# Expert loop shifted by one step, token rows of the next expert loaded from device memory

### Which function is being tuned?

```python
def moe_swiglu(h, w_router, w_gate_up, w_down):
    t = h.reshape(B * S, D)                      # 256 x 1024
    logits = (t @ w_router).astype(F32)
    top_v, top_i = lax.top_k(logits, TOP_K_EXPERTS)      # 2 of 8
    gates = jax.nn.softmax(top_v, axis=-1)
    combine = jnp.sum(jax.nn.one_hot(top_i, N_EXPERTS, dtype=F32) * gates[..., None], axis=1)
    out = jnp.zeros_like(t)
    for e in range(N_EXPERTS):
        out = out + combine[:, e:e + 1].astype(t.dtype) * swiglu(t, w_gate_up[e], w_down[e])
    return out.reshape(B, S, D)

def swiglu(h, w_gate_up, w_down):
    gt, up = jnp.split(h @ w_gate_up, 2, axis=-1)        # 1024 x 7168
    return (jax.nn.silu(gt) * up) @ w_down               # 3584 x 1024

def reference(x, ...):
    h = h + even_mixer(rms_norm(h, e_norm1), ...)        # forgetting attention and gated delta rule
    h = h + swiglu(rms_norm(h, e_norm2), ...)            # 2816 wide
    h = h + odd_mixer(rms_norm(h, o_norm1), ...)         # block attention
    h = h + moe_swiglu(rms_norm(h, o_norm2), o_router, o_exp_w_gate_up, o_exp_w_down)
    return h
```

### What was edited?

The four gate and up chunks of an expert's first step are taken out of the expert's body: a prologue does them for expert 0, and from then on each expert's body ends with the first gate and up step of the next expert, and after it the last down step of its own. Only expert 0's tokens are still gathered by the permutation. For the others, ScalarE scales the normed rows once into `hs_rows`, VectorE computes a destination for each token and choice (`spots`), GpSimd writes the rows there with four indirect DMAs into `x_rows` in device memory (zeroed earlier, with one more block of rows for what is not to be kept), and the queue loads the 128 rows of the next expert as one transfer of 512 KB, which TensorE transposes in eight pieces during the last own gate and up step. The transposition of an activation now stands after the first chunk of the following step. In the prologue and at the end of a body, gate and up write the same pair of banks as step 1 does. The gate arithmetic moves from before expert 0 into the last expert. x_hi and x_lo are released by halves.

```diff
+C_ROW = C_IO8 + 8
+NCONST = C_ROW + 4
...
+    c[:, C_ROW:C_ROW + 4] = (NE + 1) * P + row + P * np.arange(4)[None, :]
...
         xT_hi = x_hi[:, :].rearrange("p (k t) -> p k t", k=KC)
...
+        hs_rows = area(4864, NT, DM)
         perm = area(3072, NT, P)
...
+            def first_loads(base):
+
+                for c, (up, k) in enumerate(((0, 0), (0, 1), (1, 0), (1, 1))):
+                    load(base + c, gu(0, 0, up, k), base + c)
+
+            def expert_loads(e, base, final):
+
+                c = 4
+                for j in range(1, ES + 1):
+                    srcs = []
+                    if j < ES:
+                        srcs += [gu(e, j, up, k) for up in range(2) for k in range(2)]
+                    elif not final:
+                        srcs += [gu(e + 1, 0, up, k) for up in range(2) for k in range(2)]
+                    srcs += [dn(e, j - 1, k) for k in range(2)]
                     for src in srcs:
                         load(base + c, src, e * PER_E + (base + c))
-                        if c == 12:
+                        if c == 16:
                             save_rows(e, base)
+                        if c == 26 and not final:
+                            load_rows(e, base)
                         c += 1
 
...
+            def load_rows(e, base):
+
+                p = (base - N_MOE) // (NE * PER_E)
+                sp.wait_ge(S["g_ps"], e + (p * NE + 1))
+                sp.wait_ge(S["x_put"], 16 * 2 * NT * (p + 1))
+                sp.dma_start(x_sb[:, :], x_rows[bass.ds(e * P + P, P), :]).then_inc(S["x_sb_in"], 16)
...
+            first_loads(N_MOE)
+            with sp.Fori(0, NE - 1) as e:
+                expert_loads(e, N_MOE, False)
+            expert_loads(NE - 1, N_MOE, True)
...
+            gp.memset(gain[:, BLK:DM], 0.0).then_inc(S["x_zero"], 1)
+            gp.wait_ge(S["x_zero"], 1)
+            for half in range(2):
+                gp.dma_start(x_rows[0:(NE + 1) * P, half * BLK:(half + 1) * BLK].rearrange("(b p) d -> p b d", p=P),
+                             gain[:, BLK:DM].unsqueeze(1).to_broadcast([P, NE + 1, BLK])).then_inc(S["x_zeroed"], 16)
...
+            gp.wait_ge(S["x_zeroed"], 32)
...
+            def put_rows(p):
+
+                gp.wait_ge(S["spot_done"], p + 1)
+                gp.wait_ge(S["rows_scaled"], NT)
+                if p == 1:
+                    gp.wait_ge(S["x_sb_in"], 16 * (NE - 1))
+                for i in range(2 * NT):
+                    gp.indirect_dma_start(x_rows[:, :], bass.IndirectOffsetOnAxis(ap=spot[:, i:i + 1], axis=0),
+                                          hs_rows[:, i % NT, :], None).then_inc(S["x_put"], 16)
...
+            put_rows(0)
...
+            def turn_x(n, acts):
+
+                pe.wait_ge(S["x_sb_in"], n)
+                pe.wait_ge(S["act_done"], acts)
+                for kc in range(KC):
+                    m = pe.transpose(bank[1 + 2 * (kc // 4)][:, (kc % 4) * P:(kc % 4 + 1) * P],
+                                     x_sb[:, kc * P:(kc + 1) * P], ident)
+                m.then_inc(S["g_ps"], 1)
...
-            def experts(p, e, final):
+            def experts(p, e, final, prologue=False):
 
                 base = N_MOE + p * NE * PER_E
-                c = [0]
+                c = [0 if prologue else 4]
...
-                def down(j):
+                def down(j, between=None):
                     pe.wait_ge(S["aT_lo"], steps(j + 1))
                     if j == 0:
                         pe.wait_ge(S["y_done"], e + (p * (NE + 2) + 1))
                             if last and (a, b) == (0, 1):
                                 m.then_inc(S["sums_half"], 1)
                         m.then_inc(S["chunk_used"], 1)
+                        if between and part == 0:
+                            between()
 
...
+                    slot = j % 2 if j else 1
                     for q in range(4):
-                        m = pe.transpose(bank[6][:, q * P:(q + 1) * P], act[:, j % 2, q * P:(q + 1) * P], ident)
+                        m = pe.transpose(bank[6][:, q * P:(q + 1) * P], act[:, slot, q * P:(q + 1) * P], ident)
...
-                for j in range(ES):
-                    if j == 0:
-                        pe.wait_ge(S["xl_done"], e + (p * NE + 49))
-                        pe.wait_ge(S["act_done"], steps(0))
-                    elif j >= 2:
-                        pe.wait_ge(S["act_done"], steps(j - 1))
+                def gate_up(j):
+
+                    first = prologue or j == ES
+                    slot = 1 if first else j % 2
+                    if not prologue:
+                        pe.wait_ge(S["act_done"], steps(1 if j == 1 else j - 1))
                     for w in range(2):
                         for half in range(2):
                             k = chunk()
-                            if w == 1 and half == 0 and j == 1:
-                                turn_act(0)
+                            if first and w == 0:
+                                pe.wait_ge(S["xe_lo"], e * 2 + (2 * (p * NE + (0 if prologue else 1)) + half + 1))
                             for kc in range(4):
                                 at = (4 * half + kc) * P
-                                m = passes(bank[2 * w + j % 2][:, :], (x_hi[:, at:at + P], x_lo[:, at:at + P]),
+                                m = passes(bank[2 * w + slot][:, :], (x_hi[:, at:at + P], x_lo[:, at:at + P]),
                                            split_w(k, kc * BLK, BLK),
                                            half == 0 and kc == 0, half == 1 and kc == 3)
                             m.then_inc(S["chunk_used"], 1)
-                    if j >= 1:
-                        down(j - 1)
-                    if j >= 1:
-                        turn_act(j)
+                            if w == 0 and half == 0 and not prologue:
+                                turn_act(j - 1)
+                            if w == 1 and half == 0 and j == ES - 1 and not final and not prologue:
+                                turn_x(e * 16 + (16 * p * (NE - 1) + 16), steps(ES - 1))
+                if prologue:
+                    gate_up(0)
+                    return
+                for j in range(1, ES if final else ES + 1):
+                    gate_up(j)
                     if final and j == 5:
 
                         pe.wait_ge(S["permc_done"], p + 1)
                         for t in range(NT):
                             m = pe.transpose(bank[7][:, t * P:(t + 1) * P], permc[:, t, :], ident)
                         m.then_inc(S["permT_ps"], 1)
-                if not final:
-                    gather(e + (p * NE + 2))
-                down(ES - 1)
-
-            pe.wait_ge(S["hg_done"], NT)
+                    down(j - 1, (lambda: turn_act(ES - 1)) if final and j == ES - 1 else None)
+                if final:
+                    down(ES - 1)
 
             def expert_pass(p):
-                gather(p * NE + 1)
+                gather(p + 1)
+                experts(p, 0, False, True)
                 with pe.Fori(0, NE - 1) as e:
                     experts(p, e, False)
                 experts(p, NE - 1, True)
...
-        ADD_AT = [28, 30, 32, 35]
-        U_LAST = [3] + [4 * (j + 1) + 2 * (j - 1) - 1 for j in range(1, ES)]
+        ADD_AT = [24, 26, 28, 30]
+        UP_LAST = {6 * j - 3: j for j in range(1, ES + 1)}
...
-            def gathered(n):
+            def gathered(n, b):
 
                 act_e.wait_ge(S["g_ps"], n)
-                for b in range(2):
-                    m = act_e.activation(x_hi[:, b * BLK:(b + 1) * BLK], bank[1 + 2 * b][:, :], ACT.Copy)
-                m.then_inc(S["xh_done"], 1)
+                act_e.activation(x_hi[:, b * BLK:(b + 1) * BLK], bank[1 + 2 * b][:, :], ACT.Copy)\
+                    .then_inc(S["xe_hi"], 1)
...
-                for c in range(PER_E):
-                    if c in U_LAST:
-                        j = U_LAST.index(c)
+                for c in range(PER_E - 4 if final else PER_E):
+                    if c in UP_LAST and not (final and UP_LAST[c] == ES):
+                        slot = UP_LAST[c] % 2
                         act_e.wait_ge(S["chunk_used"], used(c))
-                        act_e.activation(sil[:, j % 2, :], bank[j % 2][:, :], ACT.Silu).then_inc(S["act_sil"], 1)
-                    split_expert(p, e, c + SPL, final)
+                        act_e.activation(sil[:, slot, :], bank[slot][:, :], ACT.Silu).then_inc(S["act_sil"], 1)
+                    if c % 6 == 1 and not (final and c // 6 == ES - 1):
+                        turn_act(c // 6)
+                    if final and c == PER_E - 8:
+                        turn_act(ES - 1)
+                    split_expert(p, e, 4 + c + SPL)
                     if c == 0:
 
                         act_e.wait_ge(S["y_zero"], 1)
...
-                    if c - 2 in U_LAST:
-                        turn_act(U_LAST.index(c - 2))
-                    if c == U_LAST[-1] + 2 and not final:
```

(183 more changed lines are left out.)

2 lines of the change are left out of this document (removed).

### What did one profiled run look like?

How to read it: one execution, slowest core, us unless ns; L and a number is a source line. 1 busy time by engine, 2 the same in 40 slices (tenths; PEclk the granted TensorE clock), 3 DMA queues, 4 the chain that set the end, 5 groups by cost and what they waited for, 6 DMA issues and landing times.

```text
span 1528.0 us, 20551 instructions
## 1 busy us (share of the span) xinstructions
PE 1474.4 (96%) x7663; PEld 1256.5 (82%) x7663; DVE 1191.6 (78%) x1001; ACT 993.6 (65%) x850; POOL 50.1 (3%) x36
## 2 busy tenths in 40 slices
PE   7997989999998889999999999999999999999998
PEld 7887879999886778888888888888888888888786
DVE  4857666555668478988888888888898888888997
ACT  4744245444557457777777778778777777777774
POOL 1020000000030100000000000000000000000100
PEclk9998999999999989999999999999999999999999
DMA  9540135565553169999999999999999999999994
GB/s 340 169 136 1 56 110 194 186 198 182 170 198 111 42 238 391 365 345 390 373 344 380 369 354 376 380 370 346 387 362 350 387 369 337 397 375 343 367 393 169
DMA packets 196051, 433.66 MB, mean 284 GB/s; under 512 B 7026, under 2 KB 29780, under 8 KB 195876
## 3 DMA queue, kind: packets, MB, share of 16 engines
q1 hardware_dynamic: 194996, 430.12, 78.2%
q0 software_dynamic: 1008, 2.91, 0.5%
HBM read 427.76 MB, written 5.24 MB: 283 GB/s over the span
## 4 chain that ended last, share of the span: by engine, by line
PE 91%; DVE 6%; ACT 1%; issue 1%; DMA 0%; SPq 0%; POOL 0%; DVEq 0%; ACTq 0%
PE bank L483 27%; PE bank L485 27%; PE bank L484 27%; DVE w_lo L1332 2%; PE bank L722 2%; PE bank L906 2%; PE bank L951 2%; PE bank L469 1%; DMA raw<-in_e_w_in_dram 0%; ACT w_hi L1021 0%; DVE h L1899 0%; DVE att_s L1410 0%; ACT arena L1237 0%; ACT x_hi L1045 0%; DVE arena L1640 0%
## 5 line engine op out<-in xcount | busy, mean ns | idle before, releaser
L1332 DVE TENSOR_TENSOR w_lo<-raw,w_hi 128x2048 fp32r<-128x2048 f32 x402 | 919.2, 2298 | 223.5 <-ACT w_hi L1021 223.1
L1021 ACT ACTIVATE w_hi<-raw 128x2048 fp32r<-128x2048 f32 x402 | 769.7, 1917 | 307.7 <-PE bank L485 307.6
L483 PE MATMUL bank<-w_hi,x_hi 128*128 128x512 f32 x1120 | 443.4, 396 | 10.2 <-DVE x_lo L1905 5.8
L485 PE MATMUL bank<-w_lo,x_hi 128*128 128x512 f32 x1120 | 437.4, 390 | 0.0
L484 PE MATMUL bank<-w_hi,x_lo 128*128 128x512 f32 x1120 | 436.7, 390 | 0.0
L483 PEld LDWEIGHTS bank<-w_hi,x_hi 128*128 128x128 f32 x1120 | 211.0, 188 | 53.8 <-issue 7.5
L485 PEld LDWEIGHTS bank<-w_lo,x_hi 128*128 128x128 f32 x1120 | 210.8, 188 | 44.8
L484 PEld LDWEIGHTS bank<-w_hi,x_lo 128*128 128x128 f32 x1120 | 211.2, 189 | 41.9
L483 PE MATMUL bank<-w_hi,a_hi 128*128 128x512 f32 x536 | 209.7, 391 | 2.4 <-DVE a_lo L1918 2.4
L485 PE MATMUL bank<-w_lo,a_hi 128*128 128x512 f32 x536 | 208.8, 390 | 0.0
L484 PE MATMUL bank<-w_hi,a_lo 128*128 128x512 f32 x536 | 208.7, 389 | 0.0
(11 more groups left out here) (315 smaller groups left out, 914.3 us busy)
## 6 DMA issues: line engine op xcount, KB each, us to landing
raw<-in_o_exp_w_gate_up_dram SPq DMA_DIRECT2D x224, 1024.0 KB, 7.2
raw<-in_o_exp_w_down_dram SPq DMA_DIRECT2D x112, 1024.0 KB, 7.2
raw<-in_e_ffn_w_gate_up_dram SPq DMA_DIRECT2D x22, 1024.0 KB, 5.1
raw<-in_e_w_in_dram SPq DMA_DIRECT2D x14, 1024.0 KB, 12.1
raw<-in_o_w_qkv_dram SPq DMA_DIRECT2D x12, 1024.0 KB, 5.1
raw<-in_e_ffn_w_down_dram SPq DMA_DIRECT2D x11, 1024.0 KB, 4.9
raw<-in_e_w_out_dram SPq DMA_DIRECT2D x4, 1024.0 KB, 5.1
raw<-in_o_w_out_dram SPq DMA_DIRECT2D x4, 1024.0 KB, 4.9
```

What stands on the lines that cost most here:

```text
L483: pe.matmul(dst, lhs[0], rhs[0], start=first, stop=False, skip_group_check=True)
L485: return pe.matmul(dst, lhs[0], rhs[1], start=False, stop=final, skip_group_check=True)
L1021: act_e.activation(w_hi[:, k % SPL, :], raw[:, k % RAW, :], ACT.Copy).then_inc(S["hi_done"], 1)
L1332: dve.tensor_tensor(w_lo[:, k % SPL, :], raw[:, k % RAW, :], w_hi[:, k % SPL, :].bitcast(f32), ALU.subtract).then_inc(S["lo_done"], 1)
```

### How fast was the old version?

| | before |
|---|---|
| median of 3 runs | 1528.67 us (1528.21 to 1530.4) |
| profiled execution, its own time | 1529.92 us |
| its span in the trace | 1528.0 us |
| mean granted TensorE clock | 0.988 of full |
| TensorE busy | 1474.4 us (96%) |
| VectorE busy | 1191.6 us (78%) |
| ScalarE busy | 993.6 us (65%) |
| chain that ended last | TensorE 91%, VectorE 6%, ScalarE 1%, issue 1% |
| read from device memory | 427.76 MB |

### Did it help?

Change in run time: -1.5%.

The changed kernel takes 1507.05 us (median of 4, 1505.17 to 1507.05) where the kernel before takes 1528.92 us beside it: a ratio of 0.9849, 95% interval 0.9837 to 0.9862, 21.9 us less. The profiled executions have spans of 1505.2 and 1528.0 us, 22.8 us apart.

A forecast was written before the change was run, and what follows sets the result against it. The prediction took TensorE to bound the expert stretch, with transfers as the danger. It summed 1528.7 - 18.8 (gathers) - 3 (start) - 2.4 (a_lo wait) + 3.5 (new waits) = 1508 us, range 1501 to 1518 us.

The forecast's parts named there:

- this term: Between experts: eight transposes of 0.88 us replace a 3.57 us gather, saving 2.69 us for each of seven experts, 18.8 us.
- whatever leaves TensorE's list leaves the time: Expert stretch: TensorE is the limit, busy 119.92 of every 120 us, so work taken off it is time gained.
- this wait only at the end of the last expert: Last expert: a transposed activation made one chunk earlier removes TensorE's 2.4 us wait for a_lo.
- 3 us gained before the first product: Start of experts: gate arithmetic mostly moves to the last expert and the first product needs half the x remainder; about 3 us.
- about 2 us lost to a wait for the first SiLU and product: First two steps share a pair of PSUM banks, so the second waits once for SiLU and product; about 2 us.
- 1 to 2 us of short waits: VectorE's and ScalarE's new order and more small VectorE work in the last expert cost another 1 to 2 us.
- a DMA share of 1.01 at 367 GB/s was not full engines: Transfers: engines taken as not full, though weights must come about 2.3% faster; if 367 GB/s were the ceiling, about 1540 us.
- the sign it rested on: Transfers: the queue itself spends 634.9 us waiting for a buffer, taken to show the DMA engines are not full.

### Why was the prediction right, and where it was not?

The forecast was 1508 us (1501 to 1518) and the kernel takes 1507.05 us, 1.5% less than before.

**The main cause.** In the experts TensorE sets the time (before the change it was busy for 119.92 of every 120 us), and seven gathers of 3.57 us (16 fp32 matmuls by a permutation) were each replaced by eight transposes of loaded rows, 0.87 us. From one expert's boundary to the next the kernel before takes 121.37 us and the changed one 118.41 us, and with the one boundary outside these six periods that makes 17.8 + 2.7 = 20.5 of the 22.8 us between the two traces. With the whole change but the gather put back the kernel took 1527.29 us, a ratio of 0.9979. The forecast had 18.8 us for this term, from the gathers alone; 0.26 us per expert came on top.

**The step that failed: that whatever leaves TensorE's list leaves the time.** This was the forecast's reason for counting each gather's time as gain, and it holds only if nothing else was using that time. With the rows loaded and transposed in the old loop order, the kernel took 1535.61 us, a ratio of 1.0039 (1.0025 to 1.0053) to the kernel before: slower, with less work. The gather had stood between the transposition of an expert's last activation and the down step that needs it split, and had covered the split on ScalarE and VectorE: the remainder of the split, a_lo, was ready about 0.6 us before the gather ended. Without the gather TensorE stood still for 1.98 us at each of the seven boundaries, against 2.70 us saved there, and behind six of them it ran some matmuls at 0.43 us instead of 0.23 us. From such a boundary to the next there were 122.5 us, from the one without the half clock 120.90 us, and in the kernel before 121.37 us, so it was the clock that turned a small gain into a loss. With only that transposition moved one weight chunk earlier in this kernel, ahead of the second half of the preceding down step, and no shift of the loop, it took 1509.76 us, a ratio of 0.9865. The forecast saw this wait only at the end of the last expert, where it stood in the profile as 2.4 us; it did not see that the same wait was hidden at the seven other boundaries and would come out there. The number came out all the same, because the change also makes that transposition earlier at every boundary, which the forecast counted only for the last expert. That part is luck: by the forecast's reasoning the rows in the old order would have given nearly the whole gain.

**The start, mis-sized.** The forecast had 3 us gained before the first product, as the gate arithmetic moves away, and about 2 us lost to a wait for the first SiLU and product, as two steps share a pair of PSUM banks. The first product did start 3.95 us earlier (540.36 for 544.31 us), but the wait is 4.4 us, and TensorE's clock is granted at half after it. Before, the half clock came after the 5.8 us wait ahead of the first product; now the 1.5 us wait there leaves the clock at full, and the half clock comes behind the 4.4 us wait. Counted in work done, the two kernels are level at the first boundary (651.00 and 650.98 us): nothing was gained, where these two terms gave about 1 us. With the scaling of rows and the computation of destinations put behind the first product, the wait was 2.4 us, so about half of it was theirs.

**The end.** For the new order of work, and for small VectorE work moved into the last expert, the forecast counted 1 to 2 us of short waits. The two waits of the last expert in the kernel before, 2.4 us for a_lo and 1.7 us for w_lo, are gone, and 0.5 us of new ones came; net, 2.3 us are gained from the last boundary on, about what the forecast had for the wait for a_lo alone. So the sum came within 1 us of the measured time because its errors are small and partly cancel: the gathers gave 20.5 us for 18.8 us, the start 0 for about 1 us, and the end 2.3 us for 0.4 to 1.4 us, if the short waits are laid to it.

**The transfers.** The forecast held that a DMA share of 1.01 at 367 GB/s was not full engines, since the queue spent its time waiting for free buffers. The conclusion was right and the sign it rested on was weak. The changed kernel moves 380 to 383 GB/s in the experts, with chunks landing in 8.6 us instead of 7.2 us and no wait of TensorE. The margin was thin: with two more chunks of 1 MB per expert the rate stood at 395 to 396 GB/s, chunks landed in 11.5 us, ScalarE waited up to 3.1 us for a load, and the kernel took 1512.68 us. The share of busy DMA engines was no measure of the distance, at 1.01, 1.03 and 1.04 in the kernel before, the changed one and the one with more chunks, and neither was the queue's wait for buffers, at 619.3, 611.6 and 556.5 us between 650 and 1440 us; rate and landing time were. The Trainium skill, "DMA: Bandwidth & Descriptors", section "Where 436 GB/s comes from", puts the limit of a transfer from device memory near 358 GB/s and that of the ports at 435 GB/s; the traces here are above the first already before the change (367 GB/s), so it did not bind, and the highest sustained rate seen is 396 GB/s. The Trainium skill, "Perfetto Trace Analysis", section "Roofline", says that a single active core can pass 358 GB/s and is then bounded near 435 GB/s; the trace agrees with the first half, and no run here reached the second figure.

### What carries over to other kernels?

Before counting the removal of work on the limiting engine as gain, look at what the other engines finish while that work runs: a long instruction group between a producer and its consumer may be covering a chain of splits, and it shows no wait until it is gone. When such filler is removed, move the producer earlier by as much, and look at the granted clock behind any gap that is left. For the transfers, read rate and landing time against the time that the ring of buffers allows, not the busy share or the queue's wait for buffers.

### What did the runs show of the hardware that was not expected?

- A short gap can cost more than itself. With the rows transposed in the old loop order, TensorE stood idle for 1.98 us at every boundary. At the first one seven of the next matmuls took 0.43 us instead of 0.227 us, and the granted clock over 659 to 669 us was 0.83; five more boundaries show the same loss. At one boundary of the seven the same gap left the clock over 1148 to 1170 us at 1.00, and the next boundary came after 120.90 us and not after 122.5 us. What decides between the two was not tried. In the changed kernel, at the start of the experts, a wait of 1.5 us right after the gather left the matmuls at 0.23 us, one of 4.4 us did not (0.43 us, and a granted clock of 0.53 from 555 to 561 us), where 0.5 is 1.2 GHz.
- Of the fp32 work on TensorE, a transpose of 128 by 128 takes 0.11 us in the chain (0.87 us for eight), a matmul of 128 by 128 by 128 twice that (3.57 us for sixteen, which the trace holds as 32 records). The Trainium skill, "Perfetto Trace Analysis", section "Transposes", advises the transpose operation over a standard matmul for logical transposes; the traces agree.
- With two more chunks per expert, 1 MB loads in a ring of six held 395 to 396 GB/s on one core. An estimate of what the pace of the changed kernel would have asked for is 399 GB/s (381 GB/s over 118.4 us, and 2.1 MB more).
